# Seven raw weight buffers and three high parts, split two chunks ahead, in a hybrid decoder step

## The edit

The ring has one raw buffer more in each stage, there is one high-part buffer less, and the engines split chunk i+2 at step i instead of chunk i+3. The memory taken is the same: one buffer of 128 x 2048 floats goes from one use to the other. Nothing else is changed; the splits done before step 0 are then two.

```diff
-NRAW = 6
-NRAW_FFN = 10
+NRAW = 7
+NRAW_FFN = 11
 NCONST = 14
-NHIGH = 4
-LEAD = 3
+NHIGH = 3
+LEAD = 2
```

## The computation

```python
h = rmsnorm(x, norm_mix_g)
z = h @ w_in                       # 2048 x D_IN: q, k, v, gates of GLA and HGRN2, mix_a, mix_b
o_gla, o_hgrn = chunked_gated_linear_attention(...)   # each head-gated and normed
x = x + (sigmoid(mix_a) * o_gla + sigmoid(mix_b) * o_hgrn) @ w_out
hx = rmsnorm(x, norm_xattn_g)
x = x + softmax_attention(hx @ w_mem_q, mem_k, mem_v) @ w_mem_o   # mem_k, mem_v = rmsnorm(mem) @ w_mem_k, w_mem_v
u = rmsnorm(x, norm_ffn_g) @ w_ffn_up                  # 2048 x 11008
x = x + (silu(conv3(u[:, :5504])) * u[:, 5504:]) @ w_ffn_down     # 5504 x 2048
y = rmsnorm(x, norm_final_g)
```

## Baseline

| | before |
|---|---|
| median of 3 runs | 1422.46 us (1418.9 to 1432.0) |
| profiled execution, its own time / span | 1433.35 us / 1431.5 us (core 3) |
| TensorE matmul busy | 1272.5 us, 89% of the span |
| VectorE busy | 1048.9 us, 73% |
| ScalarE busy | 806.5 us, 56% |
| DMA queue of the weights | 377.36 MB, 77.3% of 16 engines |
| chain that ended last | PE 54%, DMA 19%, DVE 16%, ACT 7% |
| the low part, L1577 | 340 times, 2277 ns each |
| the high part, L1229 | 340 times, 1899 ns each |

### Profiler output for the unedited kernel

One profiled execution on the slowest core, in us unless ns is written; L12 is line 12 of the kernel. 1 busy time (PEld: TensorE's weight loads), 2 busy tenths in 40 slices (PEclk: granted clock), 3 DMA queues, 4 the chain that ended last, 5 costly groups with the idle time before them and its releaser, 6 DMA issues.

```text
span 1431.5 us, 16833 instructions; the slowest of 8 cores (1406.1 to 1431.5 us)
## 1 busy us (share of the span) xinstructions
PE 1272.5 (89%) x6798; PEld 932.6 (65%) x6798; DVE 1048.9 (73%) x1134; ACT 806.5 (56%) x826; POOL 24.0 (2%) x48
## 2 busy tenths in 40 slices
PE   6899999799999998979999898799598898887765
PEld 3576878577788697967998586566354455455332
DVE  4775885756667788878766775377679898888776
ACT  4554553664636565667445664366555656566665
POOL 2000000000000000000000000000000000000000
PEclk9999998976768898989989999999799989998999
DMA  9977665857667777687556987699999999999994
GB/s 297 319 223 225 249 221 199 264 190 251 197 216 249 249 244 263 230 280 265 209 188 207 358 277 266 243 296 329 347 336 343 347 339 345 336 342 330 345 340 182
DMA packets 56145, 391.43 MB, mean 273 GB/s; under 512 B 6592, under 2 KB 6766, under 8 KB 11100
## 3 DMA queue, kind: packets, MB, share of 16 engines
q1 hardware_dynamic: 52916, 377.36, 77.3%
q0 software_dynamic: 3152, 13.00, 2.7%
HBM read 385.46 MB, written 4.87 MB: 273 GB/s over the span
## 4 chain that ended last, share of the span: by engine, by line
PE 54%; DMA 19%; DVE 16%; ACT 7%; issue 4%; SPq 1%; DVEq 0%; ACTq 0%
DMA raw<-in_w_rest 14%; DVE wL L1577 11%; PE B L801 6%; PE B L798 6%; PE B L818 6%; PE B L819 6%; PE B L822 5%; ACT wH L1229 5%; DMA raw<-in_w_heads 5%; PE B L923 3%; PE B L945 3%; PE B L982 2%; PE B L1022 1%; PE B L1063 1%; PE B L840 1%
## 5 line engine op out<-in xcount | busy, mean ns | idle before, releaser
L1577 DVE TENSOR_TENSOR wL<-raw,wH 128x2048 fp32r<-128x2048 f32 (+1 forms) x340 | 766.0, 2277 | 185.8 <-ACT wH L1229 185.5
L1229 ACT ACTIVATE wH<-raw 128x2048 fp32r<-128x2048 f32 (+1 forms) x340 | 640.7, 1899 | 197.6 <-DMA raw<-in_w_rest 73.1
L798 PE MATMUL B<-wH,XA 128*84 128x512 f32 (+1 forms) x708 | 212.4, 425 | 19.8 <-ACT wH L1229 13.0
L801 PE MATMUL B<-wL,XA 128*84 128x512 f32 (+1 forms) x708 | 210.4, 422 | 20.4 <-DVE wL L1577 19.8
L801 PEld LDWEIGHTS B<-wL,XA 128*84 128x84 f32 x708 | 113.8, 165 | 93.1 <-DVE wL L1577 36.9
L798 PEld LDWEIGHTS B<-wH,XA 128*84 128x84 f32 x708 | 109.2, 164 | 77.4 <-issue 22.9
L818 PE MATMUL B<-hH,wH 128*128 128x264 f32 x384 | 103.1, 302 | 4.9 <-issue 4.9
L819 PE MATMUL B<-hL,wH 128*128 128x264 f32 x384 | 101.6, 299 | 0.0
L982 PEld LDWEIGHTS B<-stack,Z 84*128 84x128 f32 x444 | 63.9, 215 | 33.3 <-ACT Z L1229 17.2
L818 PEld LDWEIGHTS B<-hH,wH 128*128 128x128 f32 x384 | 79.1, 206 | 7.6 <-issue 6.6
L819 PEld LDWEIGHTS B<-hL,wH 128*128 128x128 f32 x384 | 78.9, 206 | 0.7
(11 more groups left out here) (297 smaller groups left out, 1558.8 us busy)
## 6 DMA issues: line engine op xcount, KB each, us to landing
raw<-in_w_rest SPq DMA_DIRECT2D x187, 1024.0 KB, 18.0
raw<-in_w_heads SPq DMA_DIRECT2D x160, 1024.0 KB, 6.9
raw<-in_w_rest SPq DMA_DIRECT2D x8, 768.0 KB, 20.5
xa<-in_xa SPq DMA_DIRECT2D x4, 528.0 KB, 11.1
gtok<-in_xtok POOLq DMA_DIRECT2D x1, 2048.0 KB, 14.0
s0g<-in_s_gla POOLq DMA_DIRECT2D x4, 512.0 KB, 5.6
out_gla_s<-s0g POOLq DMA_DIRECT2D x4, 512.0 KB, 3.8
mem<-in_mem POOLq DMA_DIRECT2D x1, 2048.0 KB, 16.0
```

The lines of the kernel that those rows point to most:

```text
L798: pe.matmul(dst, X[:, q * QK + k, :], wh[:, k, :], start=(q == 0 and k == 0), stop=False)
L801: mm = pe.matmul(dst, X[:, q * QK + k, :], wl[:, k, :], start=False, stop=(st["last"] and k == QK - 1))
L1229: return act.activation(dst, src, ACT.Copy, scale=scale)
L1577: return dve.tensor_tensor(dst, x, y, op)
```

## Forecast, written ahead of the run

The prediction took TensorE to bound the kernel up to about 1000 us and the weight stream after. 1422 - 15 (earlier loads) + 11 (later splits) = 1418 us, with 8 in 10 between 1396 and 1442.

## On the chip

The kernel now needs 2.0% more time.

The changed kernel took 1452.61 us (median of four runs, 1451.93 the fastest) against 1422.75 us (four runs too): a ratio of 1.0203, 95% interval 1.0168 to 1.0237. It is slower by 2.0%, where 1418 us were forecast. The medians count every execution, also those in which one die was slower at a lower clock, and the ratios with their intervals leave these out. The profiled execution took 1452.69 us, its slowest core (core 0) has a span of 1450.9 us.

What follows compares the result with a forecast made beforehand.

Steps and rivals of the forecast that it cites:

- The step that failed: From 1000 us on: the weight stream bounds (DMA share 0.99, 342 GB/s), so neither buffer nor lead moves the end.
- The rival named: Eight head groups: side-work bursts over two chunks cost some 4 us each, 32 against 12 won, 1442 us; slower by over 1%: 0.28.
- The gain from earlier loads: Loads from 560 to 1000 us start up to one chunk earlier: about 12 us, plus 3 at the DMA-bound onset, 15 in all.
- The loss from later splits: Up to 950 us: TensorE's 14.9 us of waits for low parts grow by 7 to 22 us, likeliest 11.
- The clock as a cushion: Where TensorE is full (clock 0.71 from 300 us), idle time lost or won partly returns through the clock, keeping both terms small.

## Review

### Why the prediction was wrong

**The main cause.** The kernel became 29.9 us slower (1422.75 to 1452.61) because splitting two chunks ahead instead of three no longer carries TensorE and VectorE over each other's long steps in the up stage of the FFN (the products with `w_ffn_up` and the convolution on them). A pair of up blocks, eight chunks, rose from 23.4 to 27.3 us, the stage from 233.5 to 264.9 us. With the lead alone set to two, and all buffers as before, the stage took the same 264.9 us; with a lead of three from the FFN on, and there the fourth high part in place of the eleventh raw buffer, the changed kernel took 1428.59 us, a ratio of 1.0004 to the kernel before.

**The step that failed: "From 1000 us on the weight stream does [bound]. There neither a buffer nor the lead moves the end, since the bytes stay the same."** The loads did fill the queues (DMA share 0.99, 342 GB/s), but that tells which limit was reached, not how far the next one lay. Eight loads take 24.5 us, and VectorE's work with its short waits 23.4: about one microsecond of room in a pair. The shorter lead added 3.9 us to the second, so the bound changed hands, and the loads fell to a share of 0.94 at 311 GB/s. The forecast put this stage at nothing; it lost 31.4 us, of which the stage behind it gave 8.1 back. In the kernel before, the full queue did not even hold the engines up in the first half of the stage: on core 3 ScalarE waited 0.6 us for loads from 1060 to 1210 us, and on every core the first four pairs took 23.3 to 23.7 us, less than their eight loads, so there the added time showed in full. VectorE at 88.66 busy of 100 us beside the DMA share of 0.99 was the warning, and it stood in the row that was quoted.

**The rival named was right in its kind and wrong in its place.** Bursts of side work longer than two chunks were the mechanism, and its 1442 us were 10.6 short of the result. But it put 32 us into the eight head groups. There and in all that comes ahead of the FFN the kernel lost 6.2 us on the median core; with a lead of two in the FFN alone the ratio was already 1.0189 of 1.0203.

**The gain from earlier loads: 12 us from the buffer more in the first 1000 us, and 3 at the onset of the part full of loads.** The waits shrank as forecast: ScalarE's waits for loads up to 1000 us fell from 64.1 to 7.0 us. The size of the gain was wrong. Without the longer ring the part ahead of the FFN ended at 1063.3 us and with it at 1060.0, and in all 0.4% were between the two kernels, 6 us that are not clear of noise. Nor did the waits vanish through the ring: with the lead and the high part changed and the ring as before they were already down to 11.0 us; that this is because ScalarE asked for each chunk a step later is argued. That the work of TensorE and VectorE took the place of these waits on the chain, nearly as long as they were, is an inference and was not measured.

**The loss from later splits: 11 us ahead of the FFN.** TensorE's waits for low parts up to 950 us rose from 14.9 to 33.3 us, 18.4 more, where 11 were called likeliest and 7 to 22 possible; the row that the forecast read, L801, rose by 12.3. The direction and the range held, on different cores. Of this and the gain together 6.2 us were left as loss and not 4 as gain, on the median core of one execution each; the first part varied between cores by 27 us in the kernel before (1042.6 to 1069.5).

**The clock as a cushion.** It was said that idle time partly comes back through the clock. From 300 to 400 us the granted clock did rise from 0.71 to 0.82 as TensorE's busy time fell from 98.52 to 92.81 us, though on different cores, so this is weak evidence; and in the kernel before the clock stood at 0.97 from 100 to 200 us with TensorE busy for 98.83 of the 100, so a full TensorE alone does not tell the clock. In the up stage the clock worked the other way: after an idle gap of 3.66 us it stood at 0.50, and the unsplit chunk took 5.34 us instead of 3.63 at full clock. With four operations of the convolution left out the gap was 2.3 us and the chunk took 5.53 and 4.43 us in turn. The clock had a share in the loss: with the lead of two in the FFN alone, four cores took 264.7 to 264.9 us for the stage, with unsplit chunks of some 5.34 us, and four took 254.3 to 254.5, with unsplit chunks of 3.63 to 4.86 us. The Trainium skill, TensorE: Matmul & The Clock Gate, Part 1, names two states of the array's clock, 1.2 GHz after it was idle and 2.4 GHz when kept busy; the trace agrees, with 0.50 and 1.00 in the windows behind and ahead of the gap.

**Why two engines in a ring of waits lose so much.** Each runs its instructions in the order written: ScalarE's next high part stood behind the exponential that waits for VectorE's convolution, and VectorE's next split behind the merge that waits for TensorE. The Trainium skill, Perfetto Trace Analysis, "Tensor Engine Instruction", calls ScalarE and VectorE strict FIFO; the timeline agrees, as the copy starts at 1159.93, 0.25 us after the start of the exponential that it was written behind, with no wait of its own between them.

**What stays open.** The down stage and the tail took 8.1 us less after. That the longer up stage gave the loads time to fill the ring is an inference. With a lead of two and the old ring of 10 the same part took 122.3 us (the lead shortened in the FFN alone), 122.8 (throughout) and 123.9 (one high part less besides), 121.2 with the ring of 11, so most of the 8.1 us do not need the ring; how they divide was not measured. Nor was the longer ring tried with a lead of three and four high parts all along.

### What to carry to other kernels

A full queue does not say that the engines wait for it: look at their waits for loads, and work out the period that they would have without them, before calling a stage safe. Here 1 us of room in 24.5 stood against a change of 3.9. The lead of a split is a buffer against the longest side step of any engine in the loop, not against the average; where the step is an unsplit chunk on one side and a convolution on the other, count both. Lead and number of high parts go together, and both can be set by stage: with three high parts a lead of three took 1.0354 of the kernel before, more than a lead of two. Here a raw buffer more was not worth one unit of lead in the stage that needed it.

### What the runs showed of the hardware that was not expected

TensorE's clock fell after short gaps too, though not after every one: in the kernel before, gaps of 1.57 and 1.16 us in one pair left it at 1.00 (all windows from 1118 to 1124 us), and gaps of 1.95 and 1.11 us in the next were followed by windows at 0.50 from 1144 to 1152 us, in which groups of four products that take 1.1 us at full clock took 1.9 to 2.0. What decides between the two was not measured. Timeline and windows of the kernel before, core 3:

```profile
1118.54 1.17 PE L798 MATMUL B<-wH,XA 128*84 128x512 f32 x4 [1.57 <-ACT wH L1229]
1120.87 1.16 PE L801 MATMUL B<-wL,XA 128*84 128x512 f32 x4 [1.16 <-DVE wL L1577]
...
1142.22 1.22 PE L798 MATMUL B<-wH,XA 128*84 128x512 f32 x4 [1.95 <-ACT wH L1229]
1144.55 2.00 PE L801 MATMUL B<-wL,XA 128*84 128x512 f32 x4 [1.11 <-DVE wL L1577]
...
1147.91 1.98 PE L798 MATMUL B<-wH,XA 128*84 128x512 f32 x4
```

```profile
1142.00:1144.00 2.00, 1.22 (x4) 0.80 0.97 336
1144.00:1146.00 2.00, 1.45 (x4) 0.50 1.03 348
...
1150.00:1152.00 2.00, 2.00 (x6) 0.50 0.99 315
```

There VectorE did not wait for them; after the change the half clock lay on the loop. Six cores of the changed kernel had up stages between 264.7 and 265.0 us, where the stage of the kernel before lay between 232.1 and 235.9: while the loop of waits kept its rhythm it repeated far more exactly. The other two cores, out of the rhythm, took 257.5 and 257.7.
